# Residual rows, the norm's scale, the last output weights and the heads' weights are loaded at other steps

### What is the reference?

```python
proj = jnp.einsum('btd,de->bte', x, w_in)            # q, k, v, gate of 8 heads of 256
ret_o, S_new = retention(rq, rk, rv, S_ret)          # per sample a 256 x 256 state is read and written
h, C_new, n_new, m_new = mlstm(mq, mk, mv, ig, lf, C, n, m)
mix = jnp.einsum('bte,ed->btd', concat([ret_o, m_o]), w_out)
x1 = layer_norm(ALPHA * x + mix, ln1_g, ln1_b)
ff = einsum(square(relu(einsum(x1, w_ff1))), w_ff2)
pe = einsum(p, w_pe) * sigmoid(einsum(x1, w_pe_gate))
x2 = layer_norm(ALPHA * x1 + ff + pe, ln2_g, ln2_b)
```

### What was edited?

The load of V and gate weights of the next head becomes eight pieces at steps 1 to 11 (before: two whole loads at step 1), that of q four pieces at steps 13 to 22 (before: one at 12), that of k four at 24 to 30 (before: one at 21). The last eight pieces of the output weights go to steps 0 to 3 and 5 to 8 of the late part (before: 0 to 7). Residual tiles 0 and 1 swap rooms: tile 0 is now loaded after state store 72 and tile 1 after 112. Tile 2 moves from 113 to 116, the scale of the norm from 113 to 121, tile 4 from 117 to 123; tile 3 moves from 117 to 119.

```diff
--- before.py
+++ after.py
@@ -67,6 +67,8 @@
 
 NHALF = 36
 START = 24
+VG_AT, Q_AT, K_AT = (1, 2, 4, 5, 7, 8, 10, 11), (13, 16, 19, 22), (24, 26, 28, 30)
+WO_AT = (0, 1, 2, 3, 5, 6, 7, 8)
 NSLOT = 40
 V_ORDER = (0, 1, 8, 2, 3, 4, 5, 6, 7)
 PRE = ([(0, tt) for tt in range(4)] + [(1, tt) for tt in range(4)] + [(0, tt) for tt in range(4, 8)]
@@ -326,7 +328,7 @@
     IWB = R.new([128, 16, 4], F32)
 
     WO = [R.at(o, [128, 16, 512], BF16) for o in (wr0, rot0, wr0 + 16384, xt0 + 16384)]
-    X1 = [R.at(o, [128, D], F32) for o in (qk0, si0, cs0 + 4096, xt0, xt0 + 8192, qk0 + 8320, sbf0, sst0)]
+    X1 = [R.at(o, [128, D], F32) for o in (si0, qk0, cs0 + 4096, xt0, xt0 + 8192, qk0 + 8320, sbf0, sst0)]
 
     XSZ = R.at(ve0, [128, 1536], F32)
     XS, LNGQ, LNBQ = (R.at(ve0 + 2048 * i, [128, 512], F32)[0:112, :] for i in range(3))
@@ -512,8 +514,8 @@
             if kind == "v":
                 g = OWN_G[hh, "v", b, 0]
                 np_ = np_of(b)
-                pe.wait_ge(wr_in[2], 16 * (4 + hh))
-                pe.wait_ge(wr_in[3], 16 * (4 + hh))
+                pe.wait_ge(wr_in[2], 16 * (4 + 4 * hh))
+                pe.wait_ge(wr_in[3], 16 * (4 + 4 * hh))
                 pe.wait_ge(*free_of(g))
                 for dt in range(half * 8, half * 8 + 8):
                     if b < 8:
@@ -527,7 +529,7 @@
                 return
             s = 0 if kind == "q" else 1
             t0, w = TB3[b]
-            pe.wait_ge(wr_in[s], 16 * (4 + hh))
+            pe.wait_ge(wr_in[s], 16 * (4 + 4 * hh))
             for m in range(*THIRD[half]):
                 ct, dt = divmod(m, 16)
                 g = OWN_G[hh, kind, b, ct]
@@ -1384,6 +1386,9 @@
         def load_w(hh, q, s):
             e.dma_start(out=WR[:, s], in_=w_in[hh, q]).then_inc(wr_in[s], 16)
 
+        def load_piece(hh, q, z):
+            e.dma_start(out=WR[:, q, 4 * z:4 * z + 4, :], in_=w_in[hh, q][:, 4 * z:4 * z + 4, :]).then_inc(wr_in[q], 16)
+
         def load_wo(cb, z):
             e.dma_start(out=WO[cb][:, 4 * z:4 * z + 4, :], in_=w_out[cb][:, 4 * z:4 * z + 4, :]).then_inc(wo_in[cb], 16)
 
@@ -1442,16 +1447,16 @@
         gp.wait_ge(const_in, 16 * 6)
 
         def dense(hh, i):
-            if hh < 7 and i == 12:
+            if hh < 7 and i in Q_AT:
                 gp.wait_ge(d_full, OWN_G[hh, "q", 2, 1] + 1)
-                load_w(hh + 1, 0, 0)
-            if hh < 7 and i == 21:
+                load_piece(hh + 1, 0, Q_AT.index(i))
+            if hh < 7 and i in K_AT:
                 gp.wait_ge(d_full, OWN_G[hh, "k", 2, 1] + 1)
-                load_w(hh + 1, 1, 1)
-            if hh > 0 and i == 1:
+                load_piece(hh + 1, 1, K_AT.index(i))
+            if hh > 0 and i in VG_AT:
                 gp.wait_ge(d_full, OWN_G[hh - 1, "v", 7, 0] + 1)
-                load_w(hh, 2, 2)
-                load_w(hh, 3, 3)
+                z = VG_AT.index(i)
+                load_piece(hh, 2 + z % 2, z // 2)
 
             if (hh, i) in ((5, 6), (5, 16), (6, 6), (6, 16)):
                 gp.wait_ge(qk_pool, 48)
@@ -1550,9 +1555,9 @@
 
         def late_loads(z):
 
-            if z < 8:
+            if z in WO_AT:
                 gp.wait_ge(d_full, LAST_OWN + 1)
-                load_wo(2 + z // 4, z % 4)
+                load_wo(2 + WO_AT.index(z) // 4, WO_AT.index(z) % 4)
             if z == 28:
                 gp.wait_ge(t_free, T_USE["turn", 7, 8] + 1)
                 e.dma_start(out=WPG[0][:], in_=w_pg[0]).then_inc(wpg0_in, 16)
@@ -1717,20 +1722,22 @@
             if n == 72:
                 for z in range(4):
                     sp.wait_ge(sp_out[z], 16)
-                load_x(1)
+                load_x(0)
             if n == 112:
                 sp.wait_ge(m_free, M_USE["sc", 6, 7] + 1)
                 sp.wait_ge(qm_dve, 7)
-                load_x(0)
-            if n == 113:
+                load_x(1)
+            if n == 116:
                 sp.wait_ge(o_full, 56)
                 load_x(2)
+            if n == 119:
+                sp.wait_ge(d_full, LAST_OWN + 1)
+                load_x(3)
+            if n == 121:
                 for z in range(4, 7):
                     sp.wait_ge(sp_out[z], 48)
                 load_ln(LNG, 0)
-            if n == 117:
-                sp.wait_ge(d_full, LAST_OWN + 1)
-                load_x(3)
+            if n == 123:
                 load_x(4)
         sp.wait_ge(o_full, 64)
         sp.wait_ge(x_full, 64)
```

### Where does the old version spend its time?

One profiled execution on the slowest core, in us unless ns is written; L12 is line 12 of the kernel. 1 busy time (PEld: TensorE's weight loads), 2 busy tenths in 40 slices (PEclk: granted clock), 3 DMA queues, 4 the chain that ended last, 5 costly groups with the idle time before them and its releaser, 6 DMA issues.

```text
span 2144.3 us, 37252 instructions; the slowest of 8 cores (2124.6 to 2144.3 us)
## 1 busy us (share of the span) xinstructions
PE 2031.6 (95%) x13221; PEld 1172.3 (55%) x13282; DVE 846.0 (39%) x1706; ACT 535.6 (25%) x1146; POOL 554.4 (26%) x837
## 2 busy tenths in 40 slices
PE   4999999999999899979899999999999999999997
PEld 1444455565556455535588864646464655556543
DVE  0240034565445454447632283232323232322266
ACT  0001214433456556625432110101010101011111
POOL 3231014555434334322234470000000000000034
PEclk9999999999999999999999999999999999999999
DMA  9478435686678996983365444435443444354432
GB/s 160 92 118 138 81 60 132 170 202 162 149 183 186 154 194 147 170 203 68 79 131 99 70 74 79 78 61 89 69 80 59 89 69 79 60 89 79 80 108 101
DMA packets 117861, 240.72 MB, mean 112 GB/s; under 512 B 12466, under 2 KB 89778, under 8 KB 104370
## 3 DMA queue, kind: packets, MB, share of 16 engines
q0 software_dynamic: 38512, 144.40, 39.9%
q1 hardware_dynamic: 79170, 93.94, 15.7%
HBM read 338.45 MB, written 44.24 MB: 178 GB/s over the span
## 4 chain that ended last, share of the span: by engine, by line
PE 81%; DMA 10%; DVE 3%; issue 3%; POOL 1%; ACT 1%; DVEq 0%; SPq 0%; POOLq 0%; ACTq 0%
PE d L730 21%; PE d L742 19%; PE d L472 8%; PE d L520 8%; PE d L535 8%; PE d L695 6%; PE d L656 4%; DMA arena<-w_in 3%; DMA arena<-st_C 2%; DMA C_s<-arena 2%; DMA arena<-st_ret 1%; DMA arena<-w_ff 1%; PE sb L554 1%; PE d L698 1%; PE d L745 1%
## 5 line engine op out<-in xcount | busy, mean ns | idle before, releaser
L730 PE MATMUL d<-arena 128*128 128x347 bf16 (+1 forms) x3072 | 454.3, 311 | 0.0
L742 PE MATMUL d<-arena 128*128 128x512 bf16 x2001 | 439.7, 379 | 4.9 <-DMA arena<-w_ff 1.8
L730 PEld LDWEIGHTS d<-arena 128*128 128x128 bf16 x3072 | 300.3, 98 | 153.7 <-issue 0.2
L742 PEld LDWEIGHTS d<-arena 128*128 128x128 bf16 x2048 | 199.8, 98 | 244.2 <-issue 4.3
L472 PE MATMUL d<-arena 128*128 128x512 bf16 x1024 | 241.8, 389 | 32.1 <-DMA arena<-w_in 30.7
L1370 ACT ACTIVATE arena<-d 128x347 f32<-128x347 f32 (+1 forms) x192 | 88.2, 460 | 708.2 <-PE d L730 685.6
L1122 DVE TENSOR_TENSOR arena<-arena 128x347 bf16<-128x347 f32 (+1 forms) x192 | 132.6, 694 | 323.0 <-ACT arena L1370 322.7
L520 PE MATMUL d<-arena 128*128 128x512 bf16 x1024 | 251.3, 393 | 0.2 <-DVE arena L886 0.2
L535 PE MATMUL d<-arena 128*128 128x347 bf16 (+1 forms) x1536 | 246.9, 311 | 4.9 <-ACT arena L1230 4.8
L1133 DVE TENSOR_TENSOR arena<-arena,d 128x512 f32<-128x512 f32 (+1 forms) x210 | 144.4, 688 | 216.7 <-PE d L742 212.1
L535 PEld LDWEIGHTS d<-arena 128*128 128x128 bf16 x1536 | 145.1, 98 | 73.3 <-issue 5.9
(11 more groups left out here) (228 smaller groups left out, 1798.3 us busy)
## 6 DMA issues: line engine op xcount, KB each, us to landing
arena<-w_in POOLq DMA_DIRECT2D x44, 1024.0 KB, 11.5
arena<-w_ff POOLq DMA_DIRECT2D x64, 512.0 KB, 5.6
arena<-w_ff POOLq DMA_DIRECT2D x32, 1024.0 KB, 9.1
arena<-st_ret SPq DMA_DIRECT2D x64, 256.0 KB, 4.5
retS_s<-arena SPq DMA_DIRECT2D x64, 256.0 KB, 4.3
arena<-st_C SPq DMA_DIRECT2D x64, 256.0 KB, 5.4
C_s<-arena SPq DMA_DIRECT2D x64, 256.0 KB, 8.0
arena<-w_out POOLq DMA_DIRECT2D x16, 512.0 KB, 9.9
```

Of the source, the lines that this page charges most:

```text
L730: ins = e.matmul(DB[g % 3][:, 0:n], W1[ft % 4][:, dt, :], X1T[:, dt, t0:t0 + n], start=(dt == 0), stop=(dt == 15))
L742: ins = e.matmul(DB[g % 3][:, :], ht(f2, fl)[:, tt * 128:tt * 128 + 128], w2(f2, cb)[:, fl, :], start=first, stop=last)
```

### What were the times without the change?

| what | value |
| --- | --- |
| time, median of 3 runs | 2151.59 us (2149.94 to 2152.87) |
| the profiled execution: its time, and its slowest core's span | 2145.89 us, 2144.3 us |
| spans of the 8 cores | 2124.6 to 2144.3 us |
| TensorE busy (PE) | 2031.6 us, 95% |
| VectorE, ScalarE, GpSimd busy | 846.0, 535.6, 554.4 us |
| software DMA queue (GpSimd) | 144.40 MB, 39.9% of 16 engines |
| hardware DMA queue (SyncE) | 93.94 MB, 15.7% of 16 engines |
| `w_in` issues of 1024 KB | 44, 11.5 us from issue to landing |
| state loads of 256 KB (`st_ret`, `st_C`) | 64 and 64, 4.5 and 5.4 us to landing |
| state stores of 256 KB (`retS_s`, `C_s`) | 64 and 64, 4.3 and 8.0 us to landing |

### Faster or slower?

Change in run time: +0.52%.

The changed kernel takes 2161.68 us (median of 17 runs) against 2152.11 us of the kernel before on the same chips: a ratio of 1.0052, with a 95% interval of 1.0037 to 1.0067. It is slower by half a per cent. Ratios are taken from undisturbed executions; the profile of one experiment (the pieces alone) has a lower clock on cores 0 to 3, so it is read on cores 4 to 7 only.

The account below looks back on a forecast made before the run. Between about 400 and 1000 us TensorE was taken as nearly always busy, held up beyond its own work mostly by state traffic. 8 + 8 - 3 = 13 us, from 2151.6 to 2138 us, between 2121 and 2153.

Parts of the forecast that it names:

- The late loads, 8 us gained: At 892 to 926 us, 8.9 us idle and some 2.3 us by the clock; moved loads bring back 8 of 11.
- The later loads stay ahead of their use: Late part: the loads moved later stay several steps ahead of their use; no separate time given.
- The pieces in the heads, 8 us gained: Heads: pieces shorten the state loads' queueing; 8 us over all heads, clock included; 13.5 us idle from 707 to 868 us.
- None of the pieces arrives late: Heads' weights: none of the pieces should arrive late; no separate time given.
- 84 more issues on GpSimd, charged with 3 us: GpSimd: 84 issues at 0.578 us each, 49 us of an engine with slack that TensorE awaits now and then; 3 us.
- The slower side named in the forecast: Issues ahead of awaited products, steady weight traffic slowing every state; a third of 49 us, only 8 back: 2160 us; chance 0.11.
- Its second half: Of the slower side: the steady weight traffic slows every state instead of a few; no separate time given.
- Its chance of 0.11: Whole kernel: the chance given to a result slower by over 0.2%.

Follow-up runs that it names:

- the pieces alone: The kernel before with only the quarter pieces at their new steps, the late part as before: 2163.94 and 2174.95 us, ratio 1.0113.
- the late part alone: The kernel before with everything of the change but the pieces, the heads' weights loaded whole as before: 2133.51 us, ratio 0.9949.
- the other three kernels with the pieces at the new steps: Kernel before with only the pieces (1.0113); changed kernel with GpSimd's last addition waiting for the squares (1.0012); changed kernel with residual tile 0 after store 82 (1.0023).

### Why was the prediction wrong?

The forecast was 13 us faster (2138 us); measured was 0.52% slower, 2161.68 us against 2152.11 us. The main cause is the quarter pieces of the heads' weights, issued over 30 steps of a head. Put into the kernel without the rest, they cost 1.13% (two executions, ratio 1.0113, 1.0075 to 1.0152); the rest without the pieces gains 0.51% (ratio 0.9949, 0.9932 to 0.9966). The pieces cost in two places, and the forecast had the wrong sign for one and did not see the other.

- **The late loads, 8 us gained.** Right in mechanism, a little too small. From the first output block to the first gated block the cores took 156.0 us in the mean before and 146.0 us after; the late part alone gained 11 us of the whole time. The residual rows, the norm's scale and the output weights no longer stand in the states' way: from 880 to 1080 us TensorE waited 8.1 us for the update of a state before, mean of the cores, and 0.1 us after. In the stretch from 892 to 926 us of core 2 it went from 25.1 us busy at a granted clock of 0.91 to 32.0 us at 1.00.
- **The later loads stay ahead of their use.** Wrong in part. On five cores VectorE waited 3.7 to 7.0 us for a residual row (before: at most 1.6). On three of them, 3.7 to 5.7 us, it was residual tile 3, which the change asks for later, and no wait of TensorE names the additions of that row. On cores 4 and 6, with 7.0 and 5.2 us, it was residual tile 5, whose place in SyncE's list is the old one; there TensorE stood 4.7 and 2.9 us behind it, and the stage from the first output block to the first gated block gained 0 and 2.4 us, where it gained 9 to 21 us on the others.
- **The pieces in the heads, 8 us gained.** This step failed. Heads 5 to 7 took 240.4 us before and 249.9 us after in the mean of the cores, and 269.1 us on the slowest. With the same pieces issued back to back at the old steps they took 240.0 us. So it is the new steps that cost, not the size of the pieces alone. At the new steps the states are late more often: VectorE waited 13.7 us for them from 560 to 880 us, mean of the cores, against 2.0 us before, and 4.4 us with the pieces back to back. TensorE's idle time in heads 5 to 7 rose by 7.5 us, 6.4 of them before a state's product that waits for VectorE, and the same products took 1.9 us longer at a granted clock of 0.968 instead of 0.978. The estimate of 8 us went astray in what it took the idle time for. It read 13.5 us of idle time of TensorE on core 2, from 707 to 868 us, as waits behind states. The view of waits of the kernel before for that core and stretch has none for the update of a state; its longest lines are

```profile
PE d L524 <- issue: 4.9, 4, 2.7
PE d L535 <- ACT arena L1230: 3.2, 2, 1.6
PE tb L598 <- POOL arena L1510: 2.5, 2, 1.4
```

  where "issue" is time with no releaser in the profile. From 560 to 880 us VectorE waited 5.8 us for states on core 2, 2.0 us in the mean, and on cores 0, 3 and 5 not at all; most of the 14.9 us of such waits from 400 to 1080 us lay behind 880 us, in the stretch that the late part cures. So for the states there was next to nothing to gain in the heads. Why the pieces hurt more at the new steps than back to back stays open. The records show that in heads 5 to 7 a packet of 2048 bytes took 272 ns at the new steps and 223 ns back to back, but not why.
- **None of the pieces arrives late.** Wrong in part. TensorE waited for a piece of the last head's V or gate weights on four cores: 4.8 us on core 0, the slowest, 1.7 on core 6, 1.4 on core 4 and 0.6 on core 7. On core 0 the last of the eight was asked for at 868.2 us and landed 15.8 us later. In the other three kernels with the pieces at the new steps the worst core waited 8.0, 10.4 and 13.8 us. With the loads at the old steps, whole or in pieces, TensorE waited for none.
- **84 more issues on GpSimd, charged with 3 us.** The issues as such cost nothing that the heads show (240.0 us with all 84 of them at the old steps). But they brought 7.1 us on every core at a place far behind: the last square that VectorE computes in the first feed-forward step took 5.78 us instead of 0.52, because it ran into GpSimd's four additions of the norm's bias. The first block of the second product waited 5.0 us for it, and behind the wait TensorE's granted clock was 0.50 for some us (1.00 before), which makes up the other 2 us. With one wait that keeps GpSimd's addition behind the square, the changed kernel went from a ratio of 1.0052 to 1.0012. With 84 one-element memsets in place of the pieces the square took 5.8 us as well. This was not to be had by adding durations. What the trace before could have shown is the danger: in the six parts of the same step before the last one the last square already took 5.7 to 6.0 us, without harm as nobody waited for it. In four of them it began 0.47 us ahead of the additions, as in the last part, where TensorE does wait for it and where it got away with 0.52 us.
- **The slower side named in the forecast** was issues ahead of what TensorE waits for, and steady traffic that slows every state, with 2160 us. Its second half is what the runs show in heads 5 to 7, though not in heads 1 to 4. That its time came close to the 2161.68 us measured was luck: 16 us of it were a third of GpSimd's issue time on the path, and the issues as such cost the heads nothing. Its chance of 0.11 was far too low.

The mean of the cores rose by 3.7 us only (9.5 + 7.1 - 10.0, and -2.9 in the other stages). The span of the slowest core in the profile rose by 14.6 us, because the loss in the heads falls on some cores in full: 28.7 us over the mean of before on core 0, 2.5 us under it on core 3.

Some things stay open. Heads 1 to 4 get the same pieces and lose nothing (654.9 against 655.9 us up to head 5). Heads 5 and 6 differ by a residual tile and pieces of output weights beside them and by mLSTM states throughout; asking for the tile ten states later did not help (heads 5 to 7 took 250.8 us), and the output weights' pieces were not moved. The DMA engines were already busier there, 0.85 in the mean of the cores against 0.69 in heads 1 to 4 (0.88 and 0.78 after), which fits but was not tested. Nor was it separated whether the pieces cost by being spread or by coming later: most of them are asked for several steps behind the whole loads. And what in GpSimd's stream turns the collision on is known only as far as that 84 instructions more do it.

### What carries over to other kernels?

Before a burst is spread over time, look whether anything waits during the burst, stretch by stretch, and read what ended the idle time that is to be won; the states here, loaded a few ahead, rode out the whole loads and suffered from the pieces spread over 30 steps. Where VectorE and GpSimd both work from SBUF in the same moment and TensorE waits for one of them, order the two with a wait; what looks free can hang on a few tens of ns and flip with an edit elsewhere. Time the parts of a change one by one: here one part gained 0.5% and the other lost 1.1%.

### What did the runs show of the hardware?

A TENSOR_TENSOR of VectorE with float32 input and bfloat16 output in SBUF (128x347) takes 0.52 us alone and up to 5.7 to 6.0 us when GpSimd's float32 TENSOR_TENSORs run beside it. The squares that took so long ended 0.4 us behind the last of a row of four additions (4.9 us): they were held for the row, not for one of it. That is not so in every case: two earlier squares of the same step, which began in the middle of an addition, took 1.0 and 1.4 us and ended 0.4 us behind that one addition, while the next was under way, on every core of every kernel. The Trainium skill, "SBUF — State Buffer", section "Who interferes with whom", says that a VectorE instruction with two SBUF inputs contends with a GpSimd instruction that reads SBUF, and calls the port pair that they share an exclusive lock; the trace agrees, 5.78 against 0.52 us. The same section has it that the order of issue decides who blocks. By the starts that the trace records this does not hold here: in every kernel without the added wait the square starts 0.47 us before the additions on every core, where it took 0.52 us as where it took 5.78. The two come within 0.05 us of missing each other, as a square of 0.52 us ends that much behind the additions' start. What decides is the same on all eight cores of a build, does not show in the recorded starts, and was turned by 84 memsets in GpSimd's stream some 440 us earlier.

A packet of 2048 bytes took 245 ns where one of 8192 bytes took 749 (core 0, 400 to 553 us), so the share of busy DMA engines rises with quarter pieces at nearly the same bytes: in the stretch of core 0 from 402 to 477 us it went from 0.72 at 173 GB/s to 0.79 at 176 GB/s. Such a packet took 272 ns in the mean in heads 5 to 7 with the pieces spread, and 223 ns with the pieces issued back to back.
